# Decode stage: when the later modulation chunks are loaded and multiplied

**Trace summary.** The page is one execution under the profiler, slowest core; times in us unless marked ns, Lnnn a source line. Parts: engine busy times, 40 slices in busy tenths (PEclk is TensorE's granted clock), DMA queues, the critical chain, the costliest instruction groups (busy, mean ns, idle before and its releaser), DMA issues.

```text
span 1809.5 us, 33545 instructions
## 1 busy us (share of the span) xinstructions
PE 1599.0 (88%) x14033; PEld 1445.3 (80%) x14033; DVE 893.5 (49%) x1570; ACT 550.9 (30%) x1046; POOL 282.7 (16%) x247
## 2 busy tenths in 40 slices
PE   4688888679999688888699899999999999999993
PEld 2355555469999667777599899999999999999993
DVE  2486677456533476665426762442442442442446
ACT  1044344333211365565433421111111111111143
POOL 3013344112000122222104400000000000000035
PEclk8699999969999899989799999999999999999996
DMA  9569899242111000000242222112112112112112
GB/s 367 228 269 364 328 373 368 73 129 68 54 47 36 21 15 11 5 16 1 71 129 93 83 72 70 35 35 70 35 35 70 35 35 70 35 35 70 58 54 99
DMA packets 116380, 183.68 MB, mean 102 GB/s; under 512 B 16718, under 2 KB 86294, under 8 KB 112172
## 3 DMA queue, kind: packets, MB, share of 16 engines
q1 hardware_dynamic: 107068, 102.04, 17.3%
q0 software_dynamic: 7424, 75.52, 10.4%
q10 hardware_dynamic: 1776, 4.51, 0.7%
HBM read 172.06 MB, written 9.94 MB: 101 GB/s over the span
## 4 chain that ended last, share of the span: by engine, by line
PE 44%; DVE 4%; ACT 2%; issue 1%; DMA 0%; POOL 0%; POOLq 0%; DVEq 0%; ACTq 0%
PE ps L1925 26%; PE ps L1935 14%; PE ps L1975 4%; DVE wf_hl L2194 0%; DVE ln_y L1699 0%; DVE ln_st L1668 0%; DVE ln_st L1708 0%; PE ps L1651 0%; DVE ln_y L1663 0%; DVE ps L2175 0%; ACT ln_y L1691 0%; DVE ps L2174 0%; DMA wo_raw<-in_w_o 0%; PE ps L1915 0%; ACT L2064 0%
## 5 line engine op out<-in xcount | busy, mean ns | idle before, releaser
L1925 PE MATMUL ps<-mix_conv,wf_hl 128*128 128x384 f32 (+1 forms) x1584 | 271.7, 320 | 0.5 <-DVE mix_attn L2188 0.5
L1925 PE MATMUL ps<-mix_attn,wf_hl 128*128 128x384 f32 (+1 forms) x1584 | 271.0, 320 | 0.0
L1935 PE MATMUL ps<-hid,wd_hl 128*128 128x384 f32 (+1 forms) x1584 | 253.8, 321 | 7.3 <-DVE ln_y L1699 5.4
L1935 PEld LDWEIGHTS ps<-hid,wd_hl 128*128 128x128 f32 x1584 | 251.6, 190 | 8.3 <-DVE ln_y L1699 5.9
L1925 PEld LDWEIGHTS ps<-mix_conv,wf_hl 128*128 128x128 f32 x1584 | 253.3, 188 | 0.8 <-issue 0.8
L1925 PEld LDWEIGHTS ps<-mix_attn,wf_hl 128*128 128x128 f32 x1584 | 253.7, 188 | 0.0
L2206 DVE TENSOR_TENSOR h<-ps,gate 128x384 f32<-128x384 f32 (+1 forms) x66 | 34.0, 516 | 303.1 <-PE ps L1925 288.5
L1723 POOL TENSOR_TENSOR ln_y<-ln_y,ln_g 128x1024 f32<-128x1024 f32 (+3 forms) x18 | 42.5, 2363 | 831.7 <-ACT ln_y L1691 831.7
L2217 DVE TENSOR_TENSOR acc<-ps,acc 128x384 f32<-128x384 f32 (+1 forms) x240 | 123.3, 515 | 95.0 <-PE ps L1935 95.0
L634 DVE STREAM_TRANSPOSE rows_T<-ring 128x1024 f32<-128x1024 f32 x128 | 150.3, 1213 | 31.1 <-DMA ring<-in_cache_latent,idx 28.2
L2068 ACT ACTIVATE hid<-h 128x384 fp32r<-128x384 f32 (+1 forms) x66 | 32.4, 491 | 237.6 <-DVE h L2206 237.6
(11 more groups left out here) (335 smaller groups left out, 2516.7 us busy)
## 6 DMA issues: line engine op xcount, KB each, us to landing
ring<-in_w_ada SPq DMA_DIRECT2D x12, 2048.0 KB, 10.5
wf_raw<-in_w_gate SPq DMA_DIRECT2D x22, 512.0 KB, 3.7
wf_raw<-in_w_up SPq DMA_DIRECT2D x22, 512.0 KB, 4.8
wd_raw<-in_w_down SPq DMA_DIRECT2D x22, 512.0 KB, 5.4
wc_raw<-in_w_in SPq DMA_DIRECT2D x24, 256.0 KB, 3.1
x_nat<-in_x_prompt SPq DMA_DIRECT2D x8, 512.0 KB, 3.9
wo_raw<-in_w_o SPq DMA_DIRECT2D x8, 512.0 KB, 4.4
ln_x<-in_x_prompt SPq DMA_DIRECT2D x8, 512.0 KB, 4.4
```

Source lines behind the costliest of these rows:

```text
L1925: last = pe.matmul(ps[:, bank, 0:tn], a, x, start=j == 0, stop=j == 3 * KD - 1)
L1935: last = pe.matmul(ps[:, 4 + q % 4, 0:tn], a, x, start=j == 0, stop=j == 5)
```

**Timings so far.**

| what | value |
|---|---|
| median of three runs | 1813.39 us |
| span of the profiled execution | 1809.5 us |
| TensorE matmul busy, whole span | 1599.0 us (88%) |
| VectorE busy, whole span | 893.5 us (49%) |
| loads of a `w_ada` chunk | 12 of 2048 KB, median 10.5 us from issue to landing |
| turning of one chunk's product back to columns (line 417, at 44.97 us) | 1.85 us |
| decode stage, last weighing starts | 350.61 us after the start |

**Reference program.**

```python
mod = (jax.nn.silu(c) @ lw['w_ada'] + lw['b_ada'])[:, None, :]      # w_ada: 1024 x 6144
sh_a, sc_a, g_a, sh_f, sc_f, g_f = jnp.split(mod, 6, axis=-1)
u = x * (1 + sc_a) + sh_a
gb, conv_in, qn, qr, lat, kr = project(u, ...)                      # needs sh_a, sc_a alone
...
q_lat = jnp.einsum('bqhd,rhd->bqhr', q_nope, w_uk)
s_past = (jnp.einsum('bqhr,bkr->bhqk', q_lat, lat_past)
          + jnp.einsum('bqhd,bkd->bhqk', q_rope, kr_past)) * SM_SCALE
...
o_lat = (jnp.einsum('bhqk,bkr->bqhr', p[..., :n_past], lat_past) + ...)
```

**Patch.** The fixed order of ring places is replaced by a table. Chunks 0 to 5 are loaded at once into the six slots, chunks 6 to 11 one after another into slot 1; groups 0 to 4 take slots 0, 2, 3, 4, 5 as chunks 0, 2, 3, 4, 5 leave them, and group 7 is the first in slot 1, after chunk 11. The first group's load waits for chunk 4 instead of chunk 2. Chunks 4 and 5 are multiplied behind the projection of the new token, chunk 6 behind the query's projection, chunks 7 to 11 in steps 2 to 6. The biases of chunks 4 to 6 are added by one instruction at the end of the chain, and the first score waits for it.

```diff
-FIRST, LATER = 4, 8
-LOADS = [("chunk", n) for n in range(FIRST)]
-for _g in range(NGR):
-    LOADS.append(("group", _g))
-    if _g % 3 == 2 and _g // 3 < LATER:
-        LOADS.append(("chunk", FIRST + _g // 3))
-PLACE = {item: u for u, item in enumerate(LOADS)}
+FIRST, IN_CHAIN, LATER = 4, 3, 5
+CHUNKS = FIRST + IN_CHAIN + LATER
+SLOT_OF = {("chunk", n): n if n < RING else 1 for n in range(CHUNKS)}
+GROUP_SLOTS = [0, 2, 3, 4, 5] + [0, 2, 1, 3, 4, 5] * (NGR // RING)
+SLOT_OF.update({("group", g): GROUP_SLOTS[g] for g in range(NGR)})
...
         def chunk_at(t):
-            n = FIRST + (t - 5) // 3
-            return n if t >= 5 and t % 3 == 2 and n < FIRST + LATER else None
+            n = FIRST + IN_CHAIN + t - 2
+            return n if t >= 2 and n < CHUNKS else None
...
@@ sync engine: loads of the chunks, stores
-                for n in range(FIRST + LATER):
-                    while n >= FIRST and 3 * (n - FIRST) + 1 > GPS * stored + 9:
-                        store(stored)
-                        stored += 1
...
+                for n in range(CHUNKS):
                     wait_free(sp, "chunk", n)
-                    sp.dma_start(chunk(n), w_ada[:, :, n * 512:(n + 1) * 512]).then_inc(ada_in[n % FIRST], 16)
-                for s in range(stored, NS):
+                    sp.dma_start(chunk(n), w_ada[:, :, n * 512:(n + 1) * 512]).then_inc(ada_in[SLOT_OF["chunk", n]], 16)
...
+                for s in range(NS):
                     store(s)
@@ GpSimd: loads of the groups
-                pool.wait_ge(ada_in[2], 16)
+                wait_chunk(pool, FIRST)
                 for g in range(NGR):
                     wait_free(pool, "group", g)
@@ ScalarE, behind the root of the norm
+                for n in range(FIRST, FIRST + IN_CHAIN):
+                    row(n)
@@ TensorE
                 def modulate(n):
-                    pe.wait_ge(ada_in[n % FIRST], 16 * (n // FIRST + 1))
-                    if n < FIRST:
+                    wait_chunk(pe, n)
+                    if n < FIRST + IN_CHAIN:
                         wait(pe, row_out, n - 1)
                     else:
                         pe.wait_ge(mod_out, n)
-                    if n == FIRST:
+                    if n == FIRST + IN_CHAIN:
                         pe.wait_ge(kn_read, 1)
...
                 pe.matmul(ps[0:NS, 4, 0:NAT - QR], gather4[:, 0:NS], nat_part[:, QR:], start=True, stop=True).then_inc(pe1, 1)
+                modulate(FIRST)
+                modulate(FIRST + 1)
                 pe.wait_ge(dve1, V["cqn"])
...
                 last.then_inc(pe1, 1)
+                turn_mod(FIRST)
+                turn_mod(FIRST + 1)
+                modulate(FIRST + 2)
                 pe.wait_ge(dve1, V["q"])
...
                 last.then_inc(pe1, 1)
+                turn_mod(FIRST + 2)
 
                 def score(g):
...
+                    if g == 0:
+                        pe.wait_ge(mod_out, FIRST + IN_CHAIN)
@@ VectorE, at the end of the chain
                 dve.wait_ge(pe1, E["k_new"])
+                dve.wait_ge(ada_turned, FIRST + IN_CHAIN)
+                at = slice(4 * FIRST, 4 * (FIRST + IN_CHAIN))
+                dve.tensor_tensor(modT[:, at, :], ps[:, 0, 0:36 * IN_CHAIN].rearrange("p (m c) -> p m c", c=9),
+                                  bT[:, at].unsqueeze(2).to_broadcast([P, 4 * IN_CHAIN, 9]), ALU.add).then_inc(mod_out, IN_CHAIN)
```

More of the change, by code:

```diff
@@ L104 @@
 RING = 6
-FIRST, LATER = 4, 8
-LOADS = [("chunk", n) for n in range(FIRST)]
-for _g in range(NGR):
-    LOADS.append(("group", _g))
-    if _g % 3 == 2 and _g // 3 < LATER:
-        LOADS.append(("chunk", FIRST + _g // 3))
-PLACE = {item: u for u, item in enumerate(LOADS)}
+FIRST, IN_CHAIN, LATER = 4, 3, 5
[3 more added lines that the diff above has]
+SLOT_OF.update({("group", g): GROUP_SLOTS[g] for g in range(NGR)})
+IN_SLOT = [[item for kind in ("chunk", "group") for item in SLOT_OF if item[0] == kind and SLOT_OF[item] == r] for r in range(RING)]
 def phase_sample(core, io, S):
@@ L178, in phase_sample @@
         wk_in = sem("w_uk_in")
-        ada_in = [sem(f"ada_in{j}") for j in range(FIRST)]
+        ada_in = [sem(f"ada_in{j}") for j in range(RING)]
         lat_in = [sem(f"lat_in{j}") for j in range(RING)]
@@ L208, in buffer @@
         def buffer(kind, n):
-            return ring[:, PLACE[kind, n] % RING]
+            return ring[:, SLOT_OF[kind, n]]
         def chunk(n):
@@ L217, in wait_free, with wait_chunk @@
         def wait_free(eng, kind, n):
-            u = PLACE[kind, n]
-            if u >= RING:
-                used, m = LOADS[u - RING]
+            held = IN_SLOT[SLOT_OF[kind, n]]
+            at = held.index((kind, n))
+            if at:
+                used, m = held[at - 1]
                 eng.wait_ge(ada_sum if used == "chunk" else weighed, m + 1)
+        def wait_chunk(eng, n):
+            eng.wait_ge(ada_in[SLOT_OF["chunk", n]], 16 * (IN_SLOT[SLOT_OF["chunk", n]].index(("chunk", n)) + 1))
         def chunk_at(t):
-            n = FIRST + (t - 5) // 3
-            return n if t >= 5 and t % 3 == 2 and n < FIRST + LATER else None
+            n = FIRST + IN_CHAIN + t - 2
+            return n if t >= 2 and n < CHUNKS else None
         def mod_row(n):
-            return 1 + n % 2 if n < FIRST else MOD
+            return 1 + n % 2 if n < FIRST + IN_CHAIN else MOD
         with nc.Block() as block:
@@ L246, in store @@
                         sp.dma_start(io["o_scratch"][s, j], row_of(s)[32 * j:32 * j + H, :]).then_inc(stored_at, 16)
-                stored = 0
-                for n in range(FIRST + LATER):
-                    while n >= FIRST and 3 * (n - FIRST) + 1 > GPS * stored + 9:
-                        store(stored)
-                        stored += 1
-                    if n == FIRST:
-                        sp.wait_ge(dve1, V["kr"])
-                        sp.dma_start(io["new_latent_sample"].rearrange("l b s r -> (l b s) r"), lat_s[:]).then_inc(out1, 16)
-                        sp.dma_start(io["new_k_rope_sample"].rearrange("l b s r -> (l b s) r"), kr_s[:]).then_inc(out1, 16)
-                    wait_free(sp, "chunk", n)
-                    sp.dma_start(chunk(n), w_ada[:, :, n * 512:(n + 1) * 512]).then_inc(ada_in[n % FIRST], 16)
-                for s in range(stored, NS):
+                for n in range(CHUNKS):
+                    wait_free(sp, "chunk", n)
+                    sp.dma_start(chunk(n), w_ada[:, :, n * 512:(n + 1) * 512]).then_inc(ada_in[SLOT_OF["chunk", n]], 16)
+                sp.wait_ge(dve1, V["kr"])
+                sp.dma_start(io["new_latent_sample"].rearrange("l b s r -> (l b s) r"), lat_s[:]).then_inc(out1, 16)
+                sp.dma_start(io["new_k_rope_sample"].rearrange("l b s r -> (l b s) r"), kr_s[:]).then_inc(out1, 16)
+                for s in range(NS):
                     store(s)
@@ L410, in turn_mod @@
                 def turn_mod(n):
-                    bank = 0 if n < FIRST else MOD
+                    bank = 0 if n < FIRST + IN_CHAIN else MOD
+                    first = max(n - FIRST, 0) * 36 if n < FIRST + IN_CHAIN else 0
                     pe.wait_ge(row_out, n + 1)
-                    wait(pe, mod_out, n)
+                    if n <= FIRST or n >= FIRST + IN_CHAIN:
+                        wait(pe, mod_out, n)
                     if n == 0:
@@ L416, in turn_mod @@
                     for m in range(4):
-                        last = pe.matmul(ps[:, bank, m * 9:m * 9 + 9], mod_part[:, n % 2, m * P:(m + 1) * P], gather4[:],
+                        last = pe.matmul(ps[:, bank, first + m * 9:first + m * 9 + 9], mod_part[:, n % 2, m * P:(m + 1) * P], gather4[:],
                                          start=True, stop=True)
@@ L666, in _ @@
                         dve.tensor_reduce(o_row[:, s % 2, KVR + 1:], m4[:, s % 2], AX_X, ALU.min).then_inc(top_out, 1)
-                dve.wait_ge(mod_out, FIRST + LATER)
+                dve.wait_ge(mod_out, CHUNKS)
                 order.mark(dve.tensor_scalar(modT[:, 2 * KD:3 * KD], modT[:, 2 * KD:3 * KD], 1.0, None, ALU.add))
```

**Effect.** New time over old: 1.0123, so slower.

The kernel became slower: 1835.61 us (median of four runs, 1833.82 to 1838.63) against 1813.61 us before, a ratio of 1.0123 with a 95% interval of 1.0105 to 1.0141. The profiled executions span 1835.3 and 1809.5 us, 25.8 us apart.

What follows compares the result with a forecast made beforehand. It took the decode stage to be bound by the new token's chain, during which transfers stop, then by the slots; with chain, waits and 27 weighings summed, these end at 342 instead of 351 us, about 9 us gained: 1804.5 us, range 1794 to 1814.

Steps and rivals of the forecast that it cites:

- The chain pays by TensorE's added work, some +10 us: In the new token's chain: three chunks and their turnings, partly filling TensorE's idle time, with the last addition lengthen it some +10 us.
- A chunk and a group, 4.5 MB, take 11.6 us in each of steps 3 to 6, so weighing 4 comes at 153 us: Slots 3 to 6: each chunk loads only after the one before was multiplied; group 3's weighing at about 146 us, group 4's 153.
- Step 2 waits for the new token's key product and multiplies, +4 us: Decode stage, slot 2: it waits for the new token's key product and multiplies a chunk, adding +4 us.
- 27 weighings at 6.78 us follow: Rest of the decode slots: after group 7's wait, +6 us, 27 undisturbed weighings of 6.78 us end at 342 instead of 351.
- The way to a slower kernel that it named: Serial chunks' load latency, 13 to 15 us each, and a chain 15 us longer add 17 us: 1821 us; slower had chance 0.16.
- freeing the later steps of chunks: Slots 7 to 31 of the decode stage: with no chunks multiplied there, they were to take the undisturbed 6.78 us each.

**Why the prediction was wrong.**

Forecast was a gain of 9 us, to 1804.5 us; the kernel lost 22 us, 1835.6 against 1813.6, so time and direction were both wrong.

- **Main cause of the loss: two kinds of load waits.** In the new token's chain TensorE stood 16.5 us before the multiplication of chunk 6, whose load had not landed, and chunks 8 to 11 went one after another through one ring slot. With the groups' loads held back until chunk 6 had landed the kernel took 1823.8 us; with chunks 8 to 11 spread over every third step it took 1821.9 us; with both it took 1810.7 us, as the kernel before (ratio 0.9995, interval 0.9977 to 1.0013). The whole loss is in these two.

- **The chain pays by TensorE's added work, some +10 us.** This step failed. The first transpose came 16.6 us later, which is near +10 us by luck, for the work fitted: the queries were ready 3.6 us earlier than before (62.9 against 66.5 us). The work was cheaper than forecast: the two chunks took 4.1 us and not twice 3.64, their turnings 1.95 us for both and not 1.85 each, and the query's projection behind them 2.11 us where it had taken 4.01, at a granted clock of 1.00 instead of 0.63 (57 to 63 us). What cost 16.5 us was chunk 6's load, which the sum took to have landed. Its 2.1 MB needed from 50.1 to 78.3 us, because the first groups' loads started at 45.5 us and took the rest of the 421 GB/s. With the groups held back TensorE waited for nothing at chunk 6 and the first transpose started at 77.3 us, under the 80.0 us of the kernel before. The prediction priced loads by bytes over the full rate and never asked what other queue's bytes would run beside them.

- **A chunk and a group, 4.5 MB, take 11.6 us in each of steps 3 to 6, so weighing 4 comes at 153 us.** The mechanism, one slot filled again only after each multiplication, was right; its price was too small. From weighing 0 to weighing 4 it was 49.5 us and not 41. A chunk landed 7.8 to 9.2 us after its issue when it was alone and 14.5 us beside the loads of groups 5 and 6, while the transfers' rate alone gives 5.4 us for 2.1 MB. As the next load cannot start before the multiplication, such a step lasts about the load's latency and the multiplication: 10.0 to 18.1 us from weighing to weighing.

- **Step 2 waits for the new token's key product and multiplies, +4 us.** Near: 5.2 us in all, 3.2 of it the wait.

- **27 weighings at 6.78 us follow.** This term was mis-sized, and it is half of the miss: the last weighing came at 374.3 us and not at 342, and 16 of these 32 us arose from weighing 4 on, with the wait for group 7 (the chain gave 6.6, step 2 gave 1.2, the steps up to weighing 4 gave 8.3). 6.78 us was read from 338 to 345 us, where no load ran any more. From weighing 5 to 31 a step took 7.55 us (196.2 us for 26). With the later half of the groups not loaded, 19 steps took 6.78 us each, against 7.52 us with the loads. These long steps, and 7.0 us of wait for chunk 7, are what still stood against a gain in the kernel with both edits, 1810.7 us.

- **The way to a slower kernel that it named**, a chain longer by 15 us and 13 to 15 us of latency for each serial chunk, was what happened in kind: the chain was 16.6 us longer, though by a load and not by work. Of the four latencies one was that long, 14.5 us; the others were 8.9, 9.2 and 7.8 us. It got 0.16 and a price of 1821 us, since the long steps behind it were left at 6.78 us.

- **What was right:** freeing the later steps of chunks gave 18.4 us between weighings 5 and 31. It was smaller than the 42.1 us lost before them.

That the groups' loads delay the chunk is shown; how the transfers were shared out is not. By the Trainium skill, page "DMA: Bandwidth & Descriptors", section "Queues, rings and completion order", each transfer engine takes turns between the queues that have work, a whole packet of one queue at a time; it gives 9 to 17 descriptors as typical for a packet. The trace agrees in direction: the chunk got 74 of 421 GB/s, 0.18. If a turn held equally many of the packets that the profile counts from either queue, which no run shows, the share would be 2.05 of 12.2, an estimate of 0.17: the chunk's rows are 2.05 KB, and the groups' queue moved 75.52 MB in 7424 packets, 10.2 KB each. No run changed these sizes, so the sharing is argued and not shown.

**What to carry to other kernels.**

Filling a quiet stretch of the transfers helps only if what the critical chain needs next is not in the race: hold back the loads that can wait until the load that is waited for has landed, or put the multiplication where its data surely is. A load issued only after its predecessor was used, through one slot, makes the step that needs it last its latency and the use (10.0 to 18.1 us here); give it several steps to land. And read the price of a step from a stretch with the transfers that the changed kernel will have there, not from the quiet end.

**What the runs showed of the hardware that was not expected.**

A load from one queue can be slowed several times over by those of another: a 2 MB chunk landed 7.8 to 9.2 us after its issue when alone, 14.5 us beside the loads of two groups and 28.7 us beside those of the first groups, while the transfers as a whole ran at 386 GB/s or more. Running transfers also stretched steps in which VectorE hardly waited for a load: 7.52 us against 6.78 us with the later loads left out; how they do it stays open. And work put into an idle place of TensorE can pay for itself: with two chunks multiplied where it had idled 3.50 us, the projection behind them took 2.11 us instead of 4.01, at a granted clock of 1.00 instead of 0.63, and with chunk 6's load in time the chain ended 2.7 us earlier than in the kernel before, with three chunks more in it.
